# State space scans cut into levels and placed between projections, with their parameters earlier and their finishes later

**Trace summary.** One profiled execution on the slowest core, in us unless ns is written; L12 is line 12 of the kernel. 1 busy time (PEld: TensorE's weight loads), 2 busy tenths in 40 slices (PEclk: granted clock), 3 DMA queues, 4 the chain that ended last, 5 costly groups with the idle time before them and its releaser, 6 DMA issues.

```text
span 3545.6 us, 39198 instructions
## 1 busy us (share of the span) xinstructions
PE 3130.7 (88%) x16304; PEld 2593.6 (73%) x16304; DVE 1746.8 (49%) x2554; ACT 1150.1 (32%) x2003; POOL 388.8 (11%) x329
## 2 busy tenths in 40 slices
PE   5999999999989999999999898664339899999997
PEld 3998878789769887787898687441117688887785
DVE  7133577766651335777663311449963433333344
ACT  2122566643222226676432212211122211121332
POOL 0060034210000600353100000000000000000000
PEclk8999998999999999999999999556669999999998
DMA  5111100002231111000012111000003211112111
GB/s 216 45 49 41 48 19 1 1 13 84 103 115 47 48 36 56 10 1 1 13 48 89 44 48 42 0 12 0 0 0 119 66 48 48 48 48 77 48 48 71
DMA packets 47664, 164.28 MB, mean 46 GB/s; under 512 B 8048, under 2 KB 9472, under 8 KB 45184
## 3 DMA queue, kind: packets, MB, share of 16 engines
q1 hardware_dynamic: 47488, 161.78, 13.5%
HBM read 144.99 MB, written 16.78 MB: 46 GB/s over the span
## 4 chain that ended last, share of the span: by engine, by line
PE 74%; DVE 15%; ACT 7%; issue 2%; DMA 1%; POOL 0%; SPq 0%; DVEq 0%; ACTq 0%; POOLq 0%
PE ps L337 68%; PE ps L352 5%; ACT e L355 3%; DVE tmp L364 3%; DVE st L364 2%; DVE at_nm L963 2%; ACT pt L355 1%; DMA wa<-ada 1%; DVE acc_mod L364 1%; DVE na_s L956 0%; DVE x L364 0%; ACT na_k L355 0%; ACT stk L355 0%; DVE na_q L364 0%; DVE na_kl L364 0%
## 5 line engine op out<-in xcount | busy, mean ns | idle before, releaser
L358 DVE TENSOR_TENSOR w_lo<-w_raw,w_hi 128x1024 fp32r<-128x1024 f32 (+3 forms) x147 | 171.0, 1164 | 558.6 <-ACT w_hi L355 558.6
L355 ACT ACTIVATE w_hi<-w_raw 128x1024 fp32r<-128x1024 f32 (+3 forms) x147 | 145.3, 989 | 685.7 <-PE ps L337 670.0
L355 ACT ACTIVATE e<-ps,at_nm 128x1024 f32<-128x1024 f32 x224 | 249.7, 1115 | 355.9 <-DVE at_nm L963 331.9
L337 PE MATMUL ps<-h_hi,w_hi 128*128 128x512 f32 x1040 | 323.9, 393 | 33.8 <-DVE h_lo L358 13.0
L963 DVE TENSOR_REDUCE at_nm<-ps 128x1 f32<-128x1024 f32 x224 | 268.6, 1217 | 136.2 <-PE ps L337 135.2
L337 PE MATMUL ps<-h_lo,w_hi 128*128 128x512 f32 x1040 | 322.5, 391 | 0.0
L337 PE MATMUL ps<-h_hi,w_lo 128*128 128x512 f32 x1040 | 322.3, 391 | 0.0
L337 PE MATMUL ps<-w_hi,h_hi 128*128 128x512 f32 (+3 forms) x896 | 318.5, 355 | 2.4 <-ACT lat_sq L355 1.7
L337 PE MATMUL ps<-w_lo,h_hi 128*128 128x512 f32 (+3 forms) x896 | 317.6, 354 | 0.0
L337 PE MATMUL ps<-w_hi,h_lo 128*128 128x512 f32 (+3 forms) x896 | 317.5, 354 | 0.0
L337 PE MATMUL ps<-stk,stk 96*128 96x512 f32 x832 | 256.5, 427 | 20.9 <-ACT stk L355 14.2
(11 more groups left out here) (325 smaller groups left out, 5394.9 us busy)
## 6 DMA issues: line engine op xcount, KB each, us to landing
wa<-ada SPq DMA_DIRECT2D x16, 1536.0 KB, 7.1
w_raw<-w_up SPq DMA_DIRECT2D x44, 512.0 KB, 3.5
w_raw<-w_out SPq DMA_DIRECT2D x24, 512.0 KB, 4.5
x_all<-x SPq DMA_DIRECT2D x24, 512.0 KB, 2.9
wd<-w_down SPq DMA_DIRECT2D x44, 256.0 KB, 2.6
na_bias<-na_bias SPq DMA_DIRECT2D x12, 768.0 KB, 4.2
x<-xT SPq DMA_DIRECT2D x16, 512.0 KB, 7.6
w_raw<-w_g SPq DMA_DIRECT2D x16, 512.0 KB, 3.5
```

What stands on the lines that cost most here:

```text
L337: return pe.e.matmul(out, lhsT, rhs, start=start, stop=stop)
L355: return act.e.activation(out, in_, func, **kw)
L358: return dve.e.tensor_tensor(out, a, b, op)
```

**Old kernel.**

| what | us |
|---|---|
| median of 3 runs | 3549.74 (3548.41 to 3551.59) |
| profiled execution, its own time | 3547.49 |
| its span | 3545.6 |
| TensorE busy | 3130.7 (88%) |
| VectorE busy | 1746.8 (49%) |
| ScalarE busy | 1150.1 (32%) |
| last output projection of the attention layers, from the first of its tiles alone | about 1888 to 1979 |
| projections of the second block | 1992.9 to 2202.0 |
| linear attention, first pass | 2205.7 to 2287.8 |
| linear attention, second pass | 2287.9 to 2366.2 |
| parameters, transposes, first matmuls of the scans | 2366.6 to 2397.9 |
| eight scans | 2397.9 to 2600.9 |
| finishes of the two other mixers | 2600.9 to 2662.3 |

**Computes.**

```python
h = rmsnorm(x, attn_norm)
q, k, v, g, gk_low, s5_u, rg_x, rg_gate = jnp.split(h @ w_in, splits, axis=-1)
y_gla = gla_mixer(q, k, v, g, gk_low, ...)       # linear attention, chunks of 64 tokens
y_s5 = rmsnorm(s5_mixer(s5_u, ...), s5_norm)     # complex state space model, 1024 states
y_rg = rmsnorm(rglru_mixer(rg_x, rg_gate, ...), rg_norm)
x = x + jnp.concatenate([y_gla, y_s5, y_rg], axis=-1) @ w_out

# s5_mixer
lam_bar = jnp.exp(lam * dt)
b_bar = ((lam_bar - 1.0) / lam)[..., None] * b
bu = jnp.einsum('gph,blgh->blgp', b_bar, ug)
_, states = lax.associative_scan(linear_rec_combine, (a, bu), axis=1)
y = jnp.einsum('ghp,blgp->blgh', c, states).real + d * uf
y = jax.nn.gelu(y)
y = y * jax.nn.sigmoid(y @ w_glu + b_glu)
```

**Patch.** The parameters of the state space model and their transposes are computed beside the last output projection of the attention layers. The values of linear attention are projected from eight weight tiles in the same buffers as all others, with 256 columns in each matmul. Each step of the table `S5_AFTER` puts the input or output matmuls of a scan behind one of the 23 projection tiles, and `S5_LEVELS` tells how many levels of the scans VectorE does after each. The sums over the four scans of a half are kept in PSUM. The projections use four PSUM banks in place of eight. Behind them the gates and the gated unit come first, and the other finishes lie between the parts of linear attention. Buffers are laid out anew.

```diff
+IN2_TILES = ([("u", t) for t in range(2)] + [("rgx", t) for t in range(2)] + [("low", 0)] + [("qk", t) for t in range(4)]
+             + [("v", t) for t in range(8)] + [("g", t) for t in range(4)] + [("rg_gate", t) for t in range(2)])
+V_W = 256
+S5_AFTER = {2: ((0, 0), (0, 1)), 3: ((1, 0), (1, 1)), 5: ((0, "out"), (2, 0)), 6: ((2, 1),), 7: ((1, "out"), (3, 0)),
+            8: ((3, 1),), 10: ((2, "out"), (4, 0)), 11: ((4, 1),), 13: ((3, "out"), (5, 0)), 14: ((5, 1),),
+            17: ((4, "out"), (6, 0)), 18: ((6, 1),), 19: ((5, "out"), (7, 0)), 20: ((7, 1),), 21: ((6, "out"),),
+            22: ((7, "out"),)}
+S5_LEVELS = (0, 0, 8, 11, 6, 13, 7, 13, 3, 6, 9, 2, 2, 10, 6, 2, 8, 11, 9, 10, 10, 9, 0)
...
         def pe_out1(l):
...
                 if l + 1 < LAYERS:
                     pe_mod(l + 1, t)
+                elif t >= DT - 2:
+                    pe_s5_turn(t - DT + 2)
...
         def pe_in2():
-            for j in range(len(IN2_TILES)):
-                pe_tile(in2_tile(j), 2 * (j % 4), h)
-                free_wide(2 * (j % 4), evicted.by(in2_tile(j)))
+            for k in range(DT):
+                for j in range(2):
...
+                    last = mm3_wide(in2_bank(j), [a[:, in2_tile(j) % 2, k * P:(k + 1) * P] for a in w3], [a[:, k, :] for a in h],
+                                    k == 0, k == DT - 1)
...
+            for j in range(2, len(IN2_TILES)):
+                if IN2_TILES[j][0] == "v":
+                    pe_v2(j)
+                else:
+                    pe_tile(in2_tile(j), in2_bank(j), h)
+                    free_wide(in2_bank(j), evicted.by(in2_tile(j)))
+                for n, part in S5_AFTER.get(j, ()):
+                    if part == "out":
+                        pe_s5_out(n)
+                    else:
+                        pe_s5_front(n, part)
...
         def dve_in2():
-            for j in range(1, len(IN2_TILES)):
-                dve_tile(in2_tile(j))
+            chain = dve_s5_chain()
+            for j in range(len(IN2_TILES)):
+                if j + 2 < len(IN2_TILES):
+                    dve_tile(in2_tile(j + 2))
+                for _ in range(S5_LEVELS[j]):
+                    next(chain, None)
...
+        def dve_s5_chain():
+            for n in range(8):
+                if n == 0:
+                    dve_rg_conv(0)
+                    yield
+                yield from dve_s5_scan(n)
+                if n == 3:
+                    dve_rg_conv(1)
+                    yield
+                if n == 4:
+                    dve_s5_out(0)
+                    yield
...
         def pe_mixers():
-            for t in range(2):
-                pe_gla(t)
-            pe_s5_turn()
-            pe_s5_front(0)
-            pe_s5_front(1)
             pe_rg_gates()
-            for n in range(8):
-                pe_s5_out(n)
-                if n + 2 < 8:
-                    pe_s5_front(n + 2)
-            pe_s5_finish()
-            pe_rg_finish()
+            pe_s5_glu()
+            pe_gla_gate(0)
+            pe_gla_scores(0)
+            pe_s5_sum()
+            pe_gla_out(0)
+            pe_gla_gate(1)
+            pe_rg_sum()
+            pe_gla_scores(1)
+            pe_gla_out(1)
...
         def dve_mixers():
-            for t in range(2):
-                dve_gla(t)
-            dve_s5_params()
-            dve_rg_conv()
-            dve_rg_gates()
-            dve_s5_scan(0)
-            for n in range(1, 8):
-                dve_s5_scan(n)
-                dve_s5_out(n - 1)
-            dve_s5_out(7)
+            dve_s5_out(1)
             dve_rg_inputs()
-            dve_s5_finish()
-            dve_rg_finish()
+            dve_s5_gated()
+            dve_rg_roots()
+            dve_gla(0)
+            dve_gla_states(0)
+            dve_s5_norm()
+            dve_rg_scan()
+            dve_gla_out(0)
+            dve_gla(1)
+            dve_rg_norm()
+            dve_gla_states(1)
+            dve_gla_out(1)
```

More of the change, by code:

```diff
@@ L256, in build @@
         g3 = [sb(n, kb, [P, DT, S], F32R) for n, kb in (("g_hi", H0), ("g_lo", H0 + 32))]
[L258 to L263, removed]
+        u, rgx, low = sb("u", A0, [P, 2, S]), sb("rgx", A0 + 8, [P, 2, S + RG_CONV - 1]), sb("low", A0 + 16.5, [GLA_LOW, S])
+        qk, v_tok, y = sb("qk", A0 + 20.5, [P, 4, S]), sb("v_tok", A0 + 36.5, [P, NT, GLA_V]), sb("y", A0 + 52.5, [P, 4, S])
+        tmp, st = sb("tmp", G0, [P, 2, HALF]), [sb(f"st{j}", kb, [P, 2, S]) for j, kb in enumerate((G0 + 4, T0))]
+        bt = [sb(f"bt{j}", G0 + 12 + 4 * j, [P, 2, 4, P]) for j in range(2)]
+        yr = [sb(f"yr{j}", G0 + 12 + 4 * j, [P, S]) for j in range(2)]
+        cc, glu, gates = sb("cc", G0 + 20, [P, 2, 2, P]), sb("glu", G0 + 22, [P, 2, S5_W]), sb("gates", G0 + 24, [P, 2, 2, P])
+        apow, sc, sp8 = sb("apow", G0 + 26, [P, 10, 3, 8]), sb("sc", G0 + 27, [P, 40, 8]), sb("sp8", G0 + 28.25, [P, 6, 2])
+        b_nat, prod = sb("b_nat", G0 + 28.5, [P, 2, 8, S5_IN]), sb("prod", G0 + 29.5, [P, 4, 8, S5_IN])
+        w_gk, bb = sb("w_gk", G0 + 29.5, [GLA_LOW, 2 * P]), sb("bb", T0, [P, 2, 8, P])
+        xc = [sb(f"xc{j}", kb, [P, S]) for j, kb in enumerate((A0 + 68.5, A0 + 8))]
+        ys = [sb(f"ys{j}", kb, [P, S]) for j, kb in enumerate((G0, A0 + 12.25))]
+        ra, ix = sb("ra", G0 + 4, [P, 2, S]), sb("ix", T0, [P, 2, S])
+        aa, xin = sb("aa", W0 + 8, [P, 2, S]), sb("xin", W0 + 16, [P, 2, S])
         gz, gb, gd, ge, ge4, qe, ke, kl, qb, kl_tok = (sb(f"gla_{n}", H0 + 4 * j, [P, S]) for j, n in enumerate(
@@ L267, in build @@
         gla_mask, start = sb("gla_mask", H0 + 56, [P, S]), sb("gla_start", H0 + 60, [P, S])
[L269 to L277, removed]
         gg = sb("gg", 6.25, [P, FT, S])
@@ L322, in tile_source @@
                 return A["w_out1"][stage[1], j]
+            if stage[0] == "in2":
+                kind, t = IN2_TILES[j]
+                return A["w_v2"][t // 4, t % 4] if kind == "v" else A["w_in2"][j - 8 if j > IN2_TILES.index(("v", 0)) else j]
             return A[f"w_{stage[0]}"][j]
         def tile_width(stage, j):
+            if stage[0] == "in2" and IN2_TILES[j][0] == "v":
+                return 2 * V_W
             return 2 * CHUNKS[j // 4][2] if stage[0] == "in1" else D
@@ L564, in dve_normed @@
                         stt(lo, x[:, j, :], shift[:, j:j + 1], hi, ALU.add, ALU.subtract).then_inc(*h_done.done(n, j))
[L567 to L606, removed]
         def sp_tile(T):
@@ L1510, in act_out1 @@
             for t in range(DT):
[L1511 to L1515, removed]
+                act_tile(first + t + 2)
+                if l + 1 == LAYERS:
+                    act_s5_params(t)
                 act_square(l + 1, t)
+            if l + 1 == LAYERS:
+                act.e.preload_act_table_set("natural_log_exp_and_others")
+                for part in range(2):
+                    act_s5_turn(part)
         def dve_out1(l):
@@ L1530, in dve_out1 @@
                     *added.done(l, t))
-                if t < DT - 1 or l + 1 < LAYERS:
-                    dve_tile(first + t + 2)
+                dve_tile(first + t + 2)
                 if t == 1 and l + 1 < LAYERS:
                     dve_tables(l + 1)
-                if t == DT - 2 and l + 1 == LAYERS:
-                    for k in range(DT):
-                        dve_wv(2, "gla", k)
+                next(params, None)
             if l + 1 < LAYERS:
@@ new lines, in pe_v2 @@
+        def pe_v2(j):
+            T, t0 = in2_tile(j), IN2_TILES[j][1]
+            pair = t0 % 4
+            pe.wait_ge(*w_parted.by(T))
+            for k in (2 * pair, 2 * pair + 1):
+                cols = slice((k % 2) * V_W, (k % 2 + 1) * V_W)
+                for t in range(NT):
+                    bank, at = t // 2, (t % 2) * V_W
+                    if k == 0 and at == 0:
+                        claim(bank)
+                    for a, b in ((0, 0), (0, 1), (1, 0)):
+                        last = mm(ps[:, bank, at:at + V_W], h[a][:, k, t * P:(t + 1) * P], w3[b][:, T % 2, cols],
+                                  k == 0 and at == a + b == 0, k == DT - 1 and a == 1 and at > 0)
+                    if k == DT - 1 and at:
+                        if t < NT - 1:
+                            last.then_inc(*projected.done(T, "bank", bank))
+                        bank_free[bank] = evicted.by(T, "bank", bank)
+            last.then_inc(*projected.done(T))
@@ L1584, in act_in2, with act_v2 @@
+        def act_v2(j):
+            T, t0 = in2_tile(j), IN2_TILES[j][1]
+            cols = slice((t0 // 4) * V_W, (t0 // 4 + 1) * V_W)
+            for bank in range(4):
+                act.wait_ge(*(projected.by(T, "bank", bank) if bank < 3 else projected.by(T)))
+                fn(v_tok[:, 2 * bank:2 * bank + 2, cols], ps[:, bank, :].rearrange("p (t d) -> p t d", t=2), ACT.Copy).then_inc(
+                    *evicted.done(T, "bank", bank))
         def act_in2():
             for j, (kind, t) in enumerate(IN2_TILES):
```

(284 more changed lines are left out.)

111 lines of the change are left out of this document (67 added, 44 removed).

**Forecast.** TensorE was taken to bound the second block's projections. Mixers save 251 us, less 74 (58 scan matmuls, 8 VectorE lag, 8 parameters and transposes), about 177 saved: 3373 us, range 3345 to 3408.

**Outcome.** Change in run time: -5.6%.

The kernel takes 3349.82 us after the change (median of 4 runs, 3347.63 to 3352.10) against 3550.60 us before (4 runs): a ratio of 0.9435, with a 95% interval of 0.9419 to 0.9452, or 201 us less. The profiled execution took 3347.63 us with a span of 3345.8 us.

What follows compares the result with a forecast made beforehand.

Steps and rivals of the forecast that it cites:

- the scans leave the path and their 128 records of fp32 matmuls come back at 0.45 us each, 58 us: Mixers to projections: about 234 us of scans and parameters leave the path; the scans' matmuls add 58 us to the projections.
- narrow value tiles cost nothing more: Value projections of linear attention: tiles of 256 columns add no time; 86 such matmuls ran in 10 us, against 45 of 512.
- VectorE falls behind in the middle of the projections, for 8 us: Second block's projections: with scans, convolution and weight splitting, VectorE falls behind at the narrow value tiles, plus 8 us.
- the forecast 66: Second block's projections, first projection to mixers: forecast growth of 66 us.
- parameters and transposes beside the last output projection cost 8 us: Last output projection of the attention layers: TensorE waits for the last of the short parameter operations and transposes, plus 8 us.
- the mixers take 209 us: Mixers: 460 us become about 209, with a start of 30 and linear attention passes of 94 and 85; 251 saved.
- if scans and projections took turns, 188 us of scans would come on top: Projections: in-order engines alternate instead of overlapping, 188 us on top, ending near 3561 us; held unlikely, slower overall given 0.02.

**Why the forecast held, and where it was off.**

The measured outcome is 201 us less, and its main cause is the overlap: the eight scans on VectorE, 200 us by themselves with TensorE busy only 15 of 40 us before the change, now run while TensorE multiplies the second block's projections. With all scans put back into one block near the end of the projections and all else left, the kernel took 3508.3 us against 3349.8: 158.5 of the 201 us. With the finishes put ahead of linear attention and no longer mixed into it, it took 3379.0 us: another 29 us. These two make 188 us, if they add up, which was not tried. What gives the other 13 is not shown: the parameters, the transposes and the scans' first matmuls took 31 us of the chain before, and the stage ahead of the projections is only 8 us longer after, which goes in that direction. The sums kept in PSUM take about 9 us of work from VectorE, which does not set the pace of the projections.

- **Forecast: the scans leave the path and their 128 records of fp32 matmuls come back at 0.45 us each, 58 us.** Right. (Half of the 3.79 us for four records would be 0.47 us each; 0.45 is nearer to what was measured.) The chain between the first projection and the mixers grew by 64.6 us. With half of the scans' output matmuls (32 records) left out it shrank by 11.8 us, and TensorE waited 1.8 us more for VectorE, so a record costs 0.43 us, and 128 of them 55 us. Two records of 512 columns stand for one plain fp32 product of 512 columns. The Trainium skill, FP8 and Floating Point Precision, TensorE Precision Notes, says that true FP32 takes 4 passes through the array; the trace agrees, with 0.86 us for such a product against 0.228 us for a product of the split parts, 3.8 times as much.
- **Forecast: narrow value tiles cost nothing more.** Nearly: 384 matmuls of 256 columns took 46.3 us, and 192 of 512 columns, as many as they replace, 43.8 us.
- **Forecast: VectorE falls behind in the middle of the projections, for 8 us.** This step failed, in its cause and in its size. TensorE stood idle 4.6 us in this stage, where it had no gap before, and 3.8 of them lie at the first tiles, in three waits that end at 2029.2, 2043.4 and 2059.4 us. The first is for the split of a weight tile, since the two first tiles give their buffers back at the same time. In the two others TensorE waits for ScalarE, which has to split weights and empty the projection's bank before it empties the bank of the scan's first matmuls. When the downward half of every scan was left out, 88 us of VectorE's work, the projections took 273.6 us in place of 273.7. VectorE was nearly full and still not in the way, though by little: with the 32 records left out, VectorE did set the pace, at 262 us. That the whole stage came out at 64.6 us for the forecast 66 is partly luck: the matmuls and the waits were priced about 3 us too high each, the value tiles 2.5 us too low, and 2.5 us of the growth are in none of these.
- **Forecast: parameters and transposes beside the last output projection cost 8 us.** Right: 8.2 us. TensorE stands idle 3.8 us for the last of the parameters and 3.2 us before the second of two groups of transposes, which take 1.1 us each. The forecast gave no working for the 8 us.
- **Forecast: the mixers take 209 us.** This is the term that was mis-sized, by 22 us: they took 186.7. The start up to linear attention took 23.5 us and not 30, the first pass 83.0 and not 94, the second 80.2 and not 85. The forecast added most of the norms and of the recurrence to the passes. In fact they cost 6.3 us there, shown by the order without mixing, in which linear attention started 33.3 us later and took 6.3 us less. Not all of the miss is the mixing: one group of 52 matmuls in the first pass ran for part of its time at the full clock and took 12.35 us, where it took 14.97 us before the change and 15.05 us in the order without mixing. That was luck with the clock. The reason that the trace gives is that TensorE fills that time by itself: behind the states of the first pass VectorE does 15.7 us of norms and recurrence (2339.9 to 2355.5), and beside it TensorE works on the first head's outputs from 2339.9 to 2354.1 us, and ScalarE goes on only behind these.
- **Forecast: if scans and projections took turns, 188 us of scans would come on top.** It was a real price, 158.5 us, when the scans were made to stand in a block. The forecast held it unlikely because weights are split two tiles ahead. Behind the first tiles no wait of TensorE for split weights is in the trace; that the two tiles of lead are what prevents it was not tried.

The 22 us of the mixers are nearly the whole distance between the forecast of 3373 and the measured 3350 us; the other stages came out within about 2 us each.

**What to carry to other kernels.**

A long chain on VectorE can be hidden almost whole behind a stage of dense matmuls. Here it was cut into pieces as short as a weight tile, and each engine's list was laid out so that weights are split ahead; which of the two matters more was not tried. What comes back is the TensorE time of the matmuls that move along, here 55 us, so price these first. An engine that is busy 37 of 40 us need not be the limit: ask which engine the chain of waits runs through, and test it by taking work off the suspect, and then off the limit, to see how far behind the next one is. Short norms and recurrences fit under matmuls that run at half clock for far less than their own length, here 6 to 9 us for 33.

**What the runs showed of the hardware.**

Work taken off TensorE was not all time taken off the kernel. With 32 matmul records fewer, the projections were 11.8 us shorter, and linear attention, whose instructions were the same, took 4.5 us longer. One group of 52 matmuls took 17.60 us in place of 12.35, at a granted clock of 0.50 and 0.54 in place of 0.84; with the finishes ahead of linear attention it took 15.05 us. In the first two cases TensorE had been busy 6.5 of 10 us in the window that ends before the group. Where work comes in bursts with idle time between, the level of the clock in one burst can differ between kernels that are the same from there on, and a few microseconds either way are then no sign of the edit itself.
